# One gate tile and two modulation rows in each decay head, four gate tiles behind the last head

## The edit

The stream's order and the engines' programs are changed together. Each head now has gate tile `h` and the modulation rows `8 + 2h` (bank 2) and `9 + 2h` (bank 1); gate tiles 4 to 7 come behind the last head, in banks 4 and 5 in turn, with the transposes of the last head behind the third of them. No row is left behind the heads. The number of matmuls, chunks and copies is the same.

```diff
@@ def ml_head_pe(q, h)
-        tile_unit(q, ("gate1", 2 * h), 0, hhi, hlo)
+        tile_unit(q, ("gate1", h), 0, hhi, hlo)
...
-        mod_units(q, 8 + h, 2)
+        mod_units(q, 8 + 2 * h, 2)
         if h:
             ml_turn_pe(q, h - 1)
-        tile_unit(q, ("gate1", 2 * h + 1), 1, hhi, hlo)
-        mod_turn(q, 8 + h, 2)
+        mod_turn(q, 8 + 2 * h, 2)
+        mod_units(q, 9 + 2 * h, 1)
+        mod_turn(q, 9 + 2 * h, 1)
@@ def ml_head_act(q, h)
-        q.wait_ge(*used.at("gate1", 2 * h))
-        e.activation(mgate[:, 2 * h, :], bank[0][:], ACT.Copy).then_inc(*ml_act.up("gate", 2 * h))
-        take(ml_act, "gate1", 2 * h)
+        q.wait_ge(*used.at("gate1", h))
+        e.activation(mgate[:, h, :], bank[0][:], ACT.Copy).then_inc(*ml_act.up("gate", h))
+        take(ml_act, "gate1", h)
...
         split_high(q, 2)
         if h:
             ml_high(q, h - 1)
-        split_high(q)
-        q.wait_ge(*used.at("gate1", 2 * h + 1))
-        e.activation(mgate[:, 2 * h + 1, :], bank[1][:], ACT.Copy).then_inc(*ml_act.up("gate", 2 * h + 1))
-        take(ml_act, "gate1", 2 * h + 1)
+        split_high(q, 2)
@@ def ml_head_dve(q, h)
-        mod_copy(q, 8 + h, 2)
+        mod_copy(q, 8 + 2 * h, 2)
         if h:
             ml_rows(q, h - 1)
             ml_low(q, h - 1)
-        mod_add(q, 8 + h, 2)
+        mod_add(q, 8 + 2 * h, 2)
+        mod_copy(q, 9 + 2 * h, 1)
+        mod_add(q, 9 + 2 * h, 1)
@@ def ml_out_pe(q)
-        mod_units(q, 12, 2)
-        mod_units(q, 13, 1)
-        ml_turn_pe(q, ML_HEADS - 1)
-        mod_turn(q, 12, 2)
-        mod_units(q, 14, 2)
-        mod_turn(q, 13, 1)
-        mod_units(q, 15, 1)
-        mod_turn(q, 14, 2)
-        mod_turn(q, 15, 1)
+        for u in range(ML_HEADS, KT):
+            tile_unit(q, ("gate1", u), 4 + u % 2, hhi, hlo)
+            if u == KT - 2:
+                ml_turn_pe(q, ML_HEADS - 1)
@@ def ml_out_act(q)
-        split_high(q, 4)
+        for u in range(ML_HEADS, KT):
+            split_high(q)
+            q.wait_ge(*used.at("gate1", u))
+            q.e.activation(mgate[:, u, :], bank[4 + u % 2][:], ACT.Copy).then_inc(*ml_act.up("gate", u))
+            take(ml_act, "gate1", u)
         ml_high(q, ML_HEADS - 1)
-        split_high(q, 4)
@@ def ml_out_dve(q)
         ml_normalise(q, ML_HEADS - 1)
-        mod_copy(q, 12, 2)
         ml_rows(q, ML_HEADS - 1)
-        mod_add(q, 12, 2)
-        mod_copy(q, 13, 1)
         ml_low(q, ML_HEADS - 1)
-        mod_add(q, 13, 1)
...
@@ def stream_plan()
     for h in range(ML_HEADS):
-        tile(("gate1", 2 * h), "w_in", gate + D + 2 * h * P)
-        rows(("mod", 8 + h), "w_mod", (8 + h) * 256, 256)
-        tile(("gate1", 2 * h + 1), "w_in", gate + D + (2 * h + 1) * P)
-    for j in range(12, 16):
-        rows(("mod", j), "w_mod", j * 256, 256)
+        tile(("gate1", h), "w_in", gate + D + h * P)
+        for j in (8 + 2 * h, 9 + 2 * h):
+            rows(("mod", j), "w_mod", j * 256, 256)
+    for u in range(ML_HEADS, KT):
+        tile(("gate1", u), "w_in", gate + D + u * P)
```

More of the change, by code:

```diff
@@ L889, in ml_out_pe @@
     def ml_out_pe(q):
-        mod_units(q, 12, 2)
-        mod_units(q, 13, 1)
-        ml_turn_pe(q, ML_HEADS - 1)
-        mod_turn(q, 12, 2)
-        mod_units(q, 14, 2)
-        mod_turn(q, 13, 1)
-        mod_units(q, 15, 1)
-        mod_turn(q, 14, 2)
-        mod_turn(q, 15, 1)
-    def ml_out_act(q):
-        split_high(q, 4)
+        for u in range(ML_HEADS, KT):
+            tile_unit(q, ("gate1", u), 4 + u % 2, hhi, hlo)
+            if u == KT - 2:
+                ml_turn_pe(q, ML_HEADS - 1)
+    def ml_out_act(q):
+        for u in range(ML_HEADS, KT):
[3 more added lines that the diff above has]
+            take(ml_act, "gate1", u)
         ml_high(q, ML_HEADS - 1)
-        split_high(q, 4)
     def ml_out_dve(q):
         ml_normalise(q, ML_HEADS - 1)
-        mod_copy(q, 12, 2)
         ml_rows(q, ML_HEADS - 1)
-        mod_add(q, 12, 2)
-        mod_copy(q, 13, 1)
         ml_low(q, ML_HEADS - 1)
-        mod_add(q, 13, 1)
[L913 to L916, removed]
     mem = place("x_mem", 104, [P, KT, M])
```

## The program it belongs to

```python
hm = _mlstm(q, k, v, i_pre, f_pre)                 # 4 heads of width 256, 512 tokens
hm = _rmsnorm(hm, ml_norm_g)
y_ml = _merge_heads(hm) * jax.nn.sigmoid(ml_o)
gates = jax.nn.sigmoid(h @ w_in[gate columns] + b_gate)
mixed = gates[:, :, 0] * (y_sb @ w_sb_proj) + gates[:, :, 1] * (y_ml @ w_ml_proj) + ...
...
mod = jax.nn.silu(c) @ w_mod + b_mod               # second block; 24 rows of 256 columns here
mod_c = jax.nn.silu(c_ctx) @ w_mod + b_mod
```

## Where the time went without the edit

| | |
|---|---|
| time, median of 3 runs | 2367.27 us (2364.28 to 2369.1) |
| profiled execution: time, span | 2363.53 us, 2361.7 us |
| mean granted TensorE clock | 0.971 |
| TensorE matmul busy | 2222.0 us (94%) |
| TensorE weight load busy | 1796.2 us (76%) |
| VectorE, ScalarE, GpSimd busy | 790.3, 852.7, 878.2 us |
| decay heads in the trace, first matmul of each | 530.11, 552.40, 575.18, 598.10 us |
| first matmul of the projection | 635.18 us |

### Profiler output for the unedited kernel

The page is one execution under the profiler, slowest core; times in us unless marked ns, Lnnn a source line. Parts: engine busy times, 40 slices in busy tenths (PEclk is TensorE's granted clock), DMA queues, the critical chain, the costliest instruction groups (busy, mean ns, idle before and its releaser), DMA issues.

```text
span 2361.7 us, 24480 instructions
## 1 busy us (share of the span) xinstructions
PE 2222.0 (94%) x10270; PEld 1796.2 (76%) x10270; DVE 790.3 (33%) x1167; ACT 852.7 (36%) x1249; POOL 878.2 (37%) x364
## 2 busy tenths in 40 slices
PE   7999999999898999799999979977699999999998
PEld 5877778877687868688888856766588887788886
DVE  3001112934312435521021055365622234633201
ACT  4235553435424443433133232333332223333321
POOL 3422224442233424344444412432244434444442
PEclk9999999999998999899999979999899999999999
DMA  4312222222523423333323222321223322332331
GB/s 157 99 63 108 100 105 90 90 89 72 175 101 136 141 107 112 104 102 102 98 89 99 89 67 85 118 76 45 63 91 106 94 76 82 100 105 89 107 92 51
DMA packets 62131, 228.75 MB, mean 97 GB/s; under 512 B 7012, under 2 KB 7524, under 8 KB 61510
## 3 DMA queue, kind: packets, MB, share of 16 engines
q1 hardware_dynamic: 62022, 227.19, 29.3%
HBM read 225.07 MB, written 2.10 MB: 96 GB/s over the span
## 4 chain that ended last, share of the span: by engine, by line
PE 84%; DVE 9%; ACT 4%; issue 1%; DMA 1%; POOL 0%; SPq 0%; DVEq 0%; ACTq 0%
PE bank L245 15%; PE bank L247 15%; PE bank L246 15%; PE bank L1254 4%; PE bank L1256 4%; PE bank L1255 4%; DVE ml_acc L736 2%; PE bank L266 2%; PE bank L267 2%; PE bank L268 2%; PE bank L284 2%; PE bank L286 2%; PE bank L285 2%; PE bank L527 1%; PE bank L331 1%
## 5 line engine op out<-in xcount | busy, mean ns | idle before, releaser
L225 POOL TENSOR_TENSOR wlo<-raw,whi 128x1024 fp32r<-128x1024 f32 x360 | 878.0, 2445 | 1449.4 <-ACT whi L220 1449.2
L245 PE MATMUL bank<-hhi,whi 128*128 128x512 f32 x1440 | 569.1, 395 | 2.8 <-DVE gu L2127 2.0
L246 PE MATMUL bank<-hlo,whi 128*128 128x512 f32 x1440 | 563.2, 391 | 0.0
L247 PE MATMUL bank<-hhi,wlo 128*128 128x512 f32 x1440 | 563.1, 391 | 0.0
L220 ACT ACTIVATE whi<-raw 128x1024 fp32r<-128x1024 f32 x360 | 378.3, 1054 | 477.7 <-PE bank L1256 198.8
L245 PEld LDWEIGHTS bank<-hhi,whi 128*128 128x128 f32 x1440 | 272.4, 189 | 63.3 <-issue 6.2
L246 PEld LDWEIGHTS bank<-hlo,whi 128*128 128x128 f32 x1440 | 272.1, 189 | 57.2 <-issue 1.5
L247 PEld LDWEIGHTS bank<-hhi,wlo 128*128 128x128 f32 x1440 | 272.0, 189 | 57.4
L1254 PE MATMUL bank<-ff_uhi,whi 128*128 128x512 f32 x256 | 99.6, 389 | 0.0
L1255 PE MATMUL bank<-ff_ulo,whi 128*128 128x512 f32 x256 | 99.6, 389 | 0.0
L1256 PE MATMUL bank<-ff_uhi,wlo 128*128 128x512 f32 x256 | 99.6, 389 | 0.0
(11 more groups left out here) (493 smaller groups left out, 3461.1 us busy)
## 6 DMA issues: line engine op xcount, KB each, us to landing
raw<-in_stream_dram SPq DMA_DIRECT2D x408, 512.0 KB, 3.6
x<-in_xT_dram SPq DMA_DIRECT2D x4, 512.0 KB, 5.2
resid<-in_xT_dram SPq DMA_DIRECT2D x1, 2048.0 KB, 7.4
out_dram<-result SPq DMA_DIRECT2D x4, 512.0 KB, 2.7
na_bias<-in_rpb_dram SPq DMA_DIRECT2D x1, 1792.0 KB, 7.7
x_mem<-in_memT_dram SPq DMA_DIRECT2D x1, 1024.0 KB, 4.8
ctx<-in_ctxT_dram SPq DMA_DIRECT2D x1, 1024.0 KB, 9.5
consts<-in_consts_dram SPq DMA_DIRECT2D x1, 640.0 KB, 10.5
```

The lines of the kernel that those rows point to most:

```text
L225: q.e.tensor_tensor(wlo[c % SLOTS][:], raw[c % SLOTS][:], whi[c % SLOTS][:].bitcast(F32), ALU.subtract).then_inc(*lo_made.up(*NAMES[c]))
L245: e.matmul(out, wh[:, w], hi[:, k, 0:cols], start=(k == 0), stop=False)
L246: e.matmul(out, wh[:, w], lo[:, k, 0:cols], start=False, stop=False)
L247: i = e.matmul(out, wl[:, w], hi[:, k, 0:cols], start=False, stop=(k == KT - 1))
```

## Measured

The kernel now needs 0.89% more time.

The changed kernel takes 2386.41 us (median, 2385.54 to 2388.46) where the kernel before, timed with it, takes 2367.89 us: a ratio of 1.0089 with a 95% interval of 1.0074 to 1.0103. It is 18.5 us slower. The profiled executions have spans of 2384.3 and 2361.7 us, and mean granted clocks of 0.968 and 0.971. The traces differ by 22.6 us, more than the medians, because the profiled execution of the kernel before took 2363.53 us, less than each of the four in its median.

The account below looks back on a forecast made before the run. The prediction took TensorE to bound the head stage. Lost cover of 18 + 1.5 us less a 5.6 us gain made some 14 us slower; 2 us more for the clock gave 2383 us, range 2374 to 2391.

Parts of the forecast that it names:

- The lost cover: Heads: without the second gate tile TensorE waits 6 us in each of heads 1 to 3, about 1.5 in head 0.
- Head 3: Last head: counted like heads 1 and 2, with a 6 us wait for the second modulation row's copy.
- The gap ahead of the projection: Between last head and projection: 6.1 us idle and 2.5 us clock shrink to about 3 us, gaining 5.6 us.
- The clock in the heads: After the heads' new waits: clock may fall, 2.5 us a time at rather under even odds; 2 us added.
- The sum: Whole kernel: 18 + 1.5 - 5.6, some 14 us slower, plus 2 us for the clock, giving 2383 us.

## Afterwards

### Why the prediction was right

The main cause of the 18.5 us is shown: with two modulation rows in a head and no second gate tile behind them, TensorE cannot turn the second row until VectorE has copied it, and that copy stands behind the low parts of the head before in VectorE's order. The waits were 5.8, 6.2 and 7.9 us in heads 1 to 3. With that copy, and the small one ahead of it, put before the low parts and nothing else altered, the kernel took 2366.2 us where the kernel before took 2363.6.

The prediction was 2383 us (2374 to 2391), slower, for this reason; 2386.4 us was measured. Point by point:

- The lost cover. The second gate tile of a head had kept TensorE busy while VectorE made the low parts. Without it, so the forecast, TensorE would be done by about 594 us in head 2 and would wait until 599.9, 6 us in each of heads 1 to 3, 18 us in all, and 1.5 us in head 0. Measured were 6.2 us in head 2 (594.7 to 600.9), 19.9 us in all three, and 1.4 us in head 0. The sizes came from rows of the kernel before in which nothing waited: the low parts ended 1.4 us after the tile that covered them. Here the time at which a covered chain ended could be read as the wait that remained when the cover went.
- Head 3. It was taken as like the others, and its wait was 7.9 us. Its low parts took 5.18 us in the trace, since GpSimd makes several gate tiles' low parts in a row there, beginning at 623.77. The Trainium skill, page "SBUF — State Buffer", section "SBUF: two separate sides", says that VectorE and GpSimd share a pair of ports, and that an instruction of VectorE with two inputs in SBUF and one of GpSimd that reads SBUF take it in turn, each for its whole length, the other waiting. The trace agrees: in head 2 VectorE's first low part begins at 597.41 while GpSimd's runs until 599.28, and two at 0.68 us from there end at 600.6, near the measured 600.4; with the tile's low part moved behind them the two took 1.29 us. The runs show that the length comes from running beside GpSimd; that it is the ports is the page's account, which no run here isolates.
- The gap ahead of the projection. The forecast put 6.1 us of idle and 2.5 us of low clock before, about 3 us of wait left, and so a gain of 5.6 us. The wait that was left is 2.5 us, as reckoned. The gain was smaller, about 2.5 us: by the traces the stage grew by 23.2 us, where the waits for rows (21.3) and the clock in the heads (4.4) make 25.7. What was missing is the gain on the clock: the gate tiles begin at the lower level after head 3's wait (0.91 over their stretch), and part of the projection still runs at it after its own 2.5 us. From 658.6 to 664 us the granted clock is 0.68, where it was 0.55 from 635.18 to 641 us before.
- The clock in the heads. 2 us were added for a fall of the clock behind the new waits, at "rather under even odds", and this term was too small. The level fell after each of the three waits. Heads 2 and 3 were busy for 21.10 and 21.05 us, and for 19.13 and 19.09 us with the copy put ahead, at a clock of 1.00: 2.0 us each, and 0.4 us in head 1, 4.4 us in all. Before, heads ran at 1.00.
- The sum. The forecast's terms make 15.9 us, and the traces have 23.2: 1.8 us more of waits for rows, 2.4 more of clock in the heads, and 3.1 less of gain in the gap. That the time came out only 3.4 us above the forecast is in part luck. The forecast was added to 2367.27 us, the median of three executions of the kernel before; its profiled execution took 2363.53 us, and thirteen later ones have a median of 2363.64.

The traces close: TensorE's waits in the stage grow by 23.8 - 6.5 = 17.3 us, heads 1 to 3 lose 4.4 us to the clock, and the remaining 1.5 us of the 23.2 stand in the gate tiles' lower clock, less what the projection's start gained. Against the kernel with the copy put ahead, heads 1 to 3 are 5.7, 7.6 and 9.3 us longer, 22.6 us, and the stretch of the gate tiles is 2.5 us shorter, as that kernel waits 3.1 us for tile 4: 20.1 us, where the spans of the two profiled executions (2384.3 and 2363.8) differ by 20.5 us.

What came of the change's own gain: with the copy put ahead the kernel ends within 0.2% of the kernel before, still not under it. The gap ahead of the projection is closed, but 3.1 us of wait for gate tile 4, 3.0 us for rows and 2.5 us at the end make 8.6 us, against 6.5 us before.

### What to carry to other kernels

A block of work on the bounding engine is also a cover for chains on the others. Before it is moved elsewhere, read from the trace when those chains end beneath it and what the engine needs from them next; what lies past its new arrival is the new wait. Where a copy that the bounding engine waits for shares an in-order engine with work that waits for others, put the copy first: here its place in the order was worth 18.5 us by the ratios and 20.2 by the medians, where filling the old gap gained about 2.5 us by the traces.

### What the runs showed of the hardware

The clock of TensorE fell after waits much shorter than the 6 us of the forecast: after 2.98 us behind small matmuls, in the kernel with the high parts made ahead of the split (0.57 granted in the 1.5 us from the first work that followed), and in the changed kernel after 2.53 us ahead of the projection, where the first matmuls still came at the higher level and the stretch from 660 to 662 us was then granted 0.50, which is the level of 1.2 GHz. So these waits were paid for twice, and the second payment came some matmuls late at the projection:

```profile
657.00:658.50 1.50, 0.00 (x1) 0.00 (x1) 1.29 (x2) 1.48 (x3) 0.00 (x0) 1.00 0.00 0
658.50:660.00 1.50, 1.50 (x6) 1.23 (x7) 0.00 (x0) 1.49 (x3) 0.00 (x0) 0.85 0.04 11
660.00:662.00 2.00, 2.00 (x6) 1.61 (x5) 0.00 (x0) 1.23 (x2) 1.30 (x1) 0.50 0.00 0
```

These are stretches of the kernel after around the projection's first matmul at 658.50; the clock is the third number from the right.

A second point is how VectorE's wait for GpSimd looks: the profile shows it as a longer instruction. VectorE's low part has 677 ns at the least and 2834 ns at the most in the kernel after, and 683 to 693 ns for all eight with GpSimd's work moved away.
